# The output of a decoder step turned and stored in ten pieces, and one weight split moved in the last sample

## What was changed

The output is cut into ten pieces, one per block of tokens and half of the channels, in the order of `PIECES`. Four are turned ahead of unit 14 of gate1 (as before), three more between units 14 and 15, three at the end; PSUM has four banks for them in turn. ScalarE copies the pieces of `BY_ACT`, VectorE the others, each block of the prompt to its own place in SBUF and the samples' block to a slot of the weights' ring. SyncE, not ScalarE, issues one store for each piece and waits for all of them at the end. In the last slab of the last sample ScalarE splits one weight part ahead of the exponentials and one behind them, instead of two behind.

```diff
--- before.py
+++ after.py
@@ -319,9 +319,23 @@
         row_step = sem("row_step")
         a_hi, a_lo, x_done, sc_done = sem("a_hi"), sem("a_lo"), sem("x_done"), sem("sc_done")
         x_first, y_scaled = sem("x_first"), sem("y_scaled")
-        xg_done, y_out = sem("xg_done"), [sem("y_out0"), sem("y_out1")]
+        xg_done, y_out = sem("xg_done"), sem("y_out")
 
         SG = NS // 2 * (CW - 1)
+
+        PIECES = [(0, 0), (0, 1), (1, 0), (1, 1), (2, 0), (3, 0), (4, 0), (2, 1), (3, 1), (4, 1)]
+        BY_ACT = (0, 2, 4, 6, 7, 9)
+
+        def piece_place(n):
+
+            b, q = PIECES[n]
+            t0, width = tokens[b]
+            dst = yflat[0:width, b * D:(b + 1) * D] if b < 4 else RAW[0:width, RAW0["gate1"] % RING, 0:D]
+            return dst[:, q * 512:(q + 1) * 512], bank[4 + n % 4][0:width, 0:512]
+
+        def copied(n):
+
+            return (y_copied_a, BY_ACT.index(n) + 1) if n in BY_ACT else (y_copied_v, n - sum(a < n for a in BY_ACT) + 1)
 
         def half(t, m, h):
             return t[:, m, h * H:(h + 1) * H]
@@ -591,6 +605,12 @@
             mlp(1, "mlp1")
             ple(1, "ple1")
             dense("gate1", io["ple_gate"][1], KT, 256)
+            for n, (b, q) in enumerate(PIECES):
+                sp.wait_ge(*copied(n))
+                t0, width = tokens[b]
+                dst = io["y_prompt"][0, t0:t0 + width] if b < 4 else io["y_sample"].rearrange("s t c -> (s t) c")
+                sp.dma_start(dst[:, q * 512:(q + 1) * 512], piece_place(n)[0]).then_inc(y_out, 16)
+            sp.wait_ge(y_out, 16 * len(PIECES))
 
         STAGES, GATHER = ("sq", "acc"), ("R2", "root")
         scratch = flat["acc"]
@@ -1264,6 +1284,8 @@
 
             def slab(j, i, first, last):
 
+                if last:
+                    hi_next()
                 act.wait_ge(sm_step, SM("bias", j) + NSM * i)
                 nc.scalar.activation(SP, bank[2][:, 0:256], ACT.Exp, scale=SCALE, bias=nm(j), accum_out=col(PSUMS, j))\
                     .then_inc(exp_done, 1)
@@ -1274,7 +1296,7 @@
                     nc.scalar.activation(col(ALPHA, j), nm(j - 1), ACT.Exp, scale=-1.0, bias=nm(j))\
                         .then_inc(exp_done, 1)
                 if last:
-                    hi_next(2)
+                    hi_next()
                 else:
                     for c in KEY_A:
                         key(c, j + 1 + 4 * i)
@@ -1310,28 +1332,23 @@
             after_mixer("y1", "ff1")
             mlp(1)
             gate(1)
-            def output(b):
-                t0, n = tokens[b]
-                act.wait_ge(y_turned, 2 * b + 1)
-                if b >= 2:
-                    act.wait_ge(y_out[b % 2], 16 * (b // 2))
-                nc.scalar.activation(yflat[0:n, (b % 2) * D:(b % 2) * D + 512], bank[4 + 2 * (b % 2)][0:n, 0:512],
-                                     ACT.Copy).then_inc(y_copied_a, 1)
-                act.wait_ge(y_copied_a, b + 1)
-                act.wait_ge(y_copied_v, b + 1)
-                dst = io["y_prompt"][0, t0:t0 + n] if b < 4 else io["y_sample"].rearrange("s t c -> (s t) c")
-                act.dma_start(dst, yflat[0:n, (b % 2) * D:(b % 2) * D + D]).then_inc(y_out[b % 2], 16)
+            def output(n):
+                act.wait_ge(y_turned, n + 1)
+                if PIECES[n][0] == 4:
+                    act.wait_ge(lo_done, PART0[DENSE0["gate1"] + 1])
+                dst, src = piece_place(n)
+                nc.scalar.activation(dst, src, ACT.Copy).then_inc(y_copied_a, 1)
 
             sigmoid(1, 12)
             sigmoid(1, 13)
             output(0)
-            output(1)
+            output(2)
             sigmoid(1, 14)
+            output(4)
+            output(6)
             sigmoid(1, 15)
-            for b in range(2, 5):
-                output(b)
-            act.wait_ge(y_out[0], 16 * 3)
-            act.wait_ge(y_out[1], 16 * 2)
+            output(7)
+            output(9)
             act.wait_ge(kv_out, 32 * 5)
             for q in state_out_sem:
                 act.wait_ge(q, 16 * KT)
@@ -2316,19 +2333,17 @@
             mlp(1)
             gate(1, 2, 14)
 
-            def output(b):
-                n = tokens[b][1]
-                dve.wait_ge(y_turned, 2 * b + 2)
-                if b >= 2:
-                    dve.wait_ge(y_out[b % 2], 16 * (b // 2))
-                nc.vector.tensor_copy(yflat[0:n, (b % 2) * D + 512:(b % 2) * D + D], bank[5 + 2 * (b % 2)][0:n, 0:512])\
-                    .then_inc(y_copied_v, 1)
-
-            output(0)
+            def output(n):
+                dve.wait_ge(y_turned, n + 1)
+                dst, src = piece_place(n)
+                nc.vector.tensor_copy(dst, src).then_inc(y_copied_v, 1)
+
             output(1)
-            gate(1, 14, 16)
-            for b in range(2, 5):
-                output(b)
+            output(3)
+            gate(1, 14, 15)
+            output(5)
+            gate(1, 15, 16)
+            output(8)
 
 
         @block.tensor
@@ -3025,23 +3040,26 @@
             mlp(1)
             product("gate1", "g1", 0, 14)
 
-            def turn_output(b):
-                t0, n = tokens[b]
-                for q in range(2):
-                    if b >= 2:
-                        pe.wait_ge(y_copied_v if q else y_copied_a, b - 1)
-                    for m in range(4):
-                        ins = nc.tensor.transpose(bank[4 + 2 * (b % 2) + q][0:n, m * P:(m + 1) * P],
-                                                  X[:, 4 * q + m, t0:t0 + n], ident[:, :])
-                    ins.then_inc(y_turned, 1)
+            def turn_output(n):
+                b, q = PIECES[n]
+                t0, width = tokens[b]
+                if n >= 4:
+                    pe.wait_ge(*copied(n - 4))
+                for m in range(4):
+                    ins = nc.tensor.transpose(bank[4 + n % 4][0:width, m * P:(m + 1) * P],
+                                              X[:, 4 * q + m, t0:t0 + width], ident[:, :])
+                ins.then_inc(y_turned, 1)
 
             pe.wait_ge(xg_done, XG(1, 0, KT - 1))
-            turn_output(0)
-            turn_output(1)
-            product("gate1", "g1", 14, 16)
+            for n in range(4):
+                turn_output(n)
+            product("gate1", "g1", 14, 15)
+            for n in range(4, 7):
+                turn_output(n)
+            product("gate1", "g1", 15, 16)
             pe.wait_ge(xg_done, 32)
-            for b in range(2, 5):
-                turn_output(b)
+            for n in range(7, 10):
+                turn_output(n)
 
 
 # ---- launch: one core; inputs and outputs as the reference has them ----
```

## The program it belongs to

```python
q_lat, q_rope = mla_query(h, pos, W['w_dq'][j], W['q_norm'][j], W['w_uq'][j], W['w_uk'])
if past_c is None:
    o_lat = prompt_attention(q_lat, q_rope, c_kv, k_rope, pos)
else:
    o_lat = sample_attention(q_lat, q_rope, past_c, past_kr, c_kv, k_rope)
m = mla_output(o_lat, W['w_uv'], W['w_o'][j])
...
x = x + rms_norm(m, W['norm_mix_post'][i])
h = rms_norm(x, W['norm_ff_pre'][i])
x = x + rms_norm(sq_relu_mlp(h, W['w_up'][i], W['w_down'][i]), W['norm_ff_post'][i])
x = x + jax.nn.sigmoid(x @ W['ple_gate'][i]) * (ple[i] @ W['ple_proj'][i])
```

## The kernel as it stood

| | |
|---|---|
| median of three runs | 1873.3 us |
| the profiled execution's own time | 1873.54 us |
| its span | 1871.6 us |
| mean granted clock of TensorE, share of full speed | 0.975 |
| PE busy | 1758.9 us (94%) |
| DVE / ACT / POOL busy | 910.2 / 737.4 / 966.1 us |
| share of PE in the chain that ended last | 38% |

### Its profile

One profiled execution on the slowest core, in us unless ns is written; L12 is line 12 of the kernel. 1 busy time (PEld: TensorE's weight loads), 2 busy tenths in 40 slices (PEclk: granted clock), 3 DMA queues, 4 the chain that ended last, 5 costly groups with the idle time before them and its releaser, 6 DMA issues. The chain is left out here.

```text
span 1871.6 us, 33460 instructions
## 1 busy us (share of the span) xinstructions
PE 1758.9 (94%) x12376; PEld 1585.5 (85%) x12376; DVE 910.2 (49%) x2226; ACT 737.4 (39%) x1451; POOL 966.1 (52%) x744
## 2 busy tenths in 40 slices
PE   7996899999999989989999899999989999999988
PEld 6995799988999989979766566666979999999988
DVE  5896799944224356653454444444252222222293
ACT  5555444454454444532232333333342222222332
POOL 4993799966898865674210000002545445555542
PEclk9997999999999999989999899999989999999999
DMA  7321355533445441323002055555312222212201
GB/s 212 97 86 46 129 164 170 168 131 130 140 154 180 143 128 25 103 51 108 30 1 77 26 158 150 172 151 187 129 62 76 88 90 90 90 67 81 77 23 51
DMA packets 183289, 198.55 MB, mean 106 GB/s; under 512 B 32985, under 2 KB 138035, under 8 KB 183170
## 3 DMA queue, kind: packets, MB, share of 16 engines
q1 hardware_dynamic: 178414, 191.92, 33.0%
q10 hardware_dynamic: 4756, 5.04, 0.8%
HBM read 192.14 MB, written 4.79 MB: 105 GB/s over the span
## 5 line engine op out<-in xcount | busy, mean ns | idle before, releaser
L1350 POOL TENSOR_TENSOR WL<-RAW,WH 128x1024 fp32r<-128x1024 f32 (+2 forms) x281 | 592.0, 2115 | 266.2 <-ACT WH L674 264.7
L2339 PE MATMUL bank<-AH,WH 128*128 128x288 f32 x2112 | 641.6, 304 | 48.2 <-DVE AL L1603 17.4
L2340 PE MATMUL bank<-AL,WH 128*128 128x288 f32 x2112 | 630.4, 298 | 0.0
L2341 PE MATMUL bank<-AH,WL 128*128 128x288 f32 x2112 | 629.8, 298 | 0.0
L2339 PEld LDWEIGHTS bank<-AH,WH 128*128 128x128 f32 x2112 | 404.2, 191 | 62.0 <-DVE AL L1603 19.8
L2340 PEld LDWEIGHTS bank<-AL,WH 128*128 128x128 f32 x2112 | 404.8, 192 | 1.0
L2341 PEld LDWEIGHTS bank<-AH,WL 128*128 128x128 f32 x2112 | 404.4, 191 | 0.0
L674 ACT ACTIVATE WH<-RAW 128x1024 fp32r<-128x1024 f32 (+1 forms) x283 | 293.6, 1044 | 268.5 <-PE bank L2341 268.5
L2339 PE MATMUL bank<-BH,WH 128*128 128x288 f32 (+1 forms) x1120 | 336.8, 301 | 13.7 <-DVE S L1656 4.1
L2341 PE MATMUL bank<-BH,WL 128*128 128x288 f32 (+1 forms) x1120 | 333.5, 298 | 0.0
L2340 PE MATMUL bank<-BL,WH 128*128 128x288 f32 (+1 forms) x1120 | 333.5, 298 | 0.0
(11 more groups left out here) (276 smaller groups left out, 2113.2 us busy)
## 6 DMA issues: line engine op xcount, KB each, us to landing
RAW<-in_w_up SPq DMA_DIRECT2D x48, 1024.0 KB, 5.5
RAW<-in_w_down SPq DMA_DIRECT2D x48, 1024.0 KB, 5.0
RAW<-in_cache_kv_latent SPq DMA_DIRECT2D x128, 256.0 KB, 2.8
RAW<-in_conv_pw SPq DMA_DIRECT2D x16, 512.0 KB, 7.8
RAW<-in_conv_pw SPq DMA_DIRECT2D x8, 1024.0 KB, 4.9
RAW<-in_ple_gate SPq DMA_DIRECT2D x8, 1024.0 KB, 5.0
RAW<-in_cache_k_rope SPq DMA_DIRECT2D x128, 32.0 KB, 2.8
RAW<-in_w_o SPq DMA_DIRECT2D x4, 1024.0 KB, 6.1
```

The source lines that it names most:

```text
L1350: nc.gpsimd.tensor_tensor(dst, src, hi, ALU.subtract).then_inc(lo_done, 1)
L2339: nc.tensor.matmul(out, wh, xh, start=first, stop=False)
L2340: nc.tensor.matmul(out, wh, xl, start=False, stop=False)
L2341: return nc.tensor.matmul(out, wl, xh, start=False, stop=last)
```

## On the chip

New time over old: 0.9963, so close to no change.

The changed kernel takes 1867.9 us and the kernel before, measured beside it, 1874.1 us (medians of 11 runs each; the three runs given above are among those of the kernel before): a ratio of 0.9963 with a 95% interval of 0.995 to 0.9977, that is about 6.9 us less, between 4.3 and 9.4 us. The prediction was 2.7 us less. The profiled execution of the changed kernel took 1869.81 us, its span is 1867.8 us, and TensorE's mean granted clock is 0.976.

A forecast was written before the change was run, and what follows sets the result against it. The prediction took TensorE and the engines that feed it to set the pace in both stretches. It summed 0.9 us at the split and 1.8 us at the end to 2.7 us of 1873.3: 1870.6 us, between 1869.3 and 1872.0.

The forecast's parts named there:

- The split costs the exponential nothing and brings the next step 0.9 us forward.: Last sample: one weight split fits ScalarE's idle 2.65 us, so the copy of the probabilities starts about 0.9 us earlier.
- the way to slower: Last sample: weights land only at 1298.3, exponential 1.7 us later, copy 1.2 us; 1875.9 us; slower by over 0.2%: 0.03.
- I expect the 0.9 us to reach the end.: From the last sample on: TensorE has its next products behind it, so the 0.9 us arrives at the kernel's end.
- The wait for the store goes, which with a shorter last part gives 1.8 us at the end.: Output's end: with own buffers no piece waits for a store; the span ends near 1869.8, 1.8 us earlier.
- X, the stream that is turned, comes 1.4 us later for the last turns and the last copy ends 2.0 us after that.: Output's end: X delayed 1.4 us to about 1864.3; twelve turns to 1865.7, one copy to 1866.3.
- With the same again: Output's end: last copy to span's end takes 3.5 us for issue, store and end, as in the kernel before.
- The move of twelve turns only trades places.: Output: moving twelve of 24 turns ahead of the last unit in itself gains nothing.
- The sum and the range.: Whole kernel: 0.9 + 1.8 = 2.7 us less, so 1870.6 us, between 1869.3 and 1872.0.

## Afterwards

### Why the kernel is 6.9 us faster and not 2.7

The main cause of what was missed is TensorE's clock at its pause ahead of the last MLP, some 65 us behind the moved split. Moving one weight split ahead of the exponentials brought TensorE 0.94 us forward, and with that the low stretch of the granted clock at this pause shrank from 10.2 to 3.4 us, which gave 2.1 us more (low is half speed, 1.2 GHz of 2.4). Of the 5.6 us that the two traces show behind the last exponential, 2.5 are the end of the output, 0.9 the split itself and 2.1 the clock; the timed 6.9 us has these 5.6 inside its interval. With the split moved alone the kernel was faster by 0.21% (0.12 to 0.30%), 3.9 us, with 3.05 us of it in the trace. With the changed kernel put back by 0.9 us of extra turns the long stretch returned and the extra turns cost 3.1 us in the trace; the timed runs, 0.26% faster than the kernel before (0.16 to 0.35%), do not tell that from a cost of 0.9 us. With the kernel before put back by 2.4 us of extra turns the short stretch came, and the time was 0.03% above before (from 0.07% below to 0.12% above) for all the added work. In the traces with the short stretch the clock fell 0.3 to 0.4 us before TensorE resumed, in those with the long one 1.3 to 1.4 us. Measured from the last exponential, the fall itself hardly moved: in six of the eight traces, with the split moved or not, it came 66.1 to 66.2 us behind it. What the split moved is the end of the pause, from 67.5 to 66.6 us behind the exponential. (The other two falls came at 65.2 us, with three output pieces turned late, and at 69.7 us, with the kernel before put back by 2.4 us.) Why the fall stands so steady was not tried.

- *The split costs the exponential nothing and brings the next step 0.9 us forward.* Right: 0.94 us, and ScalarE still waited 1.70 us ahead of the exponential. The wait for weights that the prediction gave as the way to slower did not come; that rival was also priced too high, as by the prediction's own rows an exponential 1.7 us later with one split of 1.0 us behind it, in place of two, puts the copy 0.7 us later and not 1.2.
- *"I expect the 0.9 us to reach the end."* This is the step that failed, by being too small. It took TensorE as a queue of work behind which a shift arrives as it is. It arrived as 0.94 + 2.1 = 3.1 us in two of the three traces that had the moved split and no added turns; in the third, which turned three output pieces late and whose clock had gone otherwise ahead of the samples, only 0.94 arrived, though its code is the same up to the pause and far behind it. The timed runs point the same way: the mean granted clock of the span was 0.975 or more in 10 of 11 runs of the changed kernel and 10 of 11 with the split alone, but in 6 of 12 with the three pieces late and 6 of 35 of the kernel before. So the 2.1 us are the likelier case and no sure part of the change; to meet them was luck, as no step of the prediction looked at the clock.
- *The wait for the store goes, which with a shorter last part gives 1.8 us at the end.* The mechanism was right. The stretch from the first turn to the end fell from 18.5 to 16.0 us, 2.5 us; with nothing changed but a buffer of its own for each block it fell to 17.3 us, so the wait for the store is 1.2 us of it.
- *X, the stream that is turned, comes 1.4 us later for the last turns and the last copy ends 2.0 us after that.* Measured 1.3 us later, counted from the first turn, and 2.15 us. Right.
- *"With the same again" from the last copy to the end, 3.5 us.* This term was mis-sized: 2.77 us (1867.8 - 1865.03), 0.76 less. The last store has 128 KB in place of 256; the DMA view of the end gives the issue to landing. The kernel before:

```profile
out_y_prompt<-Y ACTq DMA_DIRECT2D x4, 512.0 KB, 2.8
out_y_sample<-Y ACTq DMA_DIRECT2D x1, 256.0 KB, 2.9
```

The changed kernel, the median of its two sample pieces:

```profile
out_y_sample<-RAW SPq DMA_DIRECT2D x2, 128.0 KB, 2.3
```

Whether the size or the queue makes those 0.6 us was not tried apart. The Trainium skill, "DMA: Bandwidth & Descriptors", in the section "Anatomy of one DMA — SWDGE (gpsimd) path", puts the time of a DMA issued by GpSimd at about 2 us that do not depend on its size and a part that goes with the bytes; the stores here are issued by ScalarE and SyncE. The traces agree in part: half the bytes took 2.3 us, not half of 2.9, but in the kernel before the prompt's stores of 512 KB landed in 2.8 us, no later than the samples' 256 KB.
- *The move of twelve turns only trades places.* True of turns and copies, not of the stores: with the three early pieces turned behind the last unit, the last store was issued 0.46 us after its copy in place of 0.07, and the stretch was 16.7 us in place of 16.0.
- *The sum and the range.* The sum of 0.9 and 1.8 us was short by the clock's 2.1 and by 0.7 at the end. 3.1 us at the split and 2.5 at the end are 5.6 us, inside the measured 4.3 to 9.4. With the output alone the kernel was faster by 0.07% (from 0.17% faster to 0.03% slower), with the split alone by 0.21%: together 0.28%, and 0.37% was measured for both, so the parts add up within their intervals. The range of 1869.3 to 1872.0 was too narrow besides: the start of these kernels, alike in all but for the early split, ended anywhere between 1295.7 and 1300.1 us, and eight runs of the kernel before beside the changed one spread from 1868.1 to 1880.6 us.

### What to carry to other kernels

A saving ahead of a pause of TensorE need not arrive as it is: look in the windows view at the granted clock around the next pause, in more than one execution, and allow for a low stretch that comes out short or long. Add a small delay ahead of the pause, once to the changed kernel and once to the kernel before, to tell such a shift against the clock from an effect of the change. At the end of a kernel, price the last store by its own size and issue, not by the row of a larger store, and spread the stores so that the last one finds its queue free.

### What the runs showed of the hardware that was not expected

The same pause of 4.8 us was met by a low stretch of the clock of 10.2 us in five of eight traces and of 3.4 us in three, about 2 us apart in time. Added work made the short one come (23 turns in the kernel before) and go (8 turns in the changed kernel). The Trainium skill, "TensorE: Matmul & The Clock Gate", in the section "What's actually happening", says that the gate goes by TensorE's recent activity and that its step does not start anew with a kernel, so that the same kernel meets it at different points. The runs here agree in part. Two kernels with the same code up to the pause got 3.4 and 10.2 us, and a shift of 0.9 us turned the one into the other. But the meeting is not a matter of chance alone: in six of eight traces the clock fell 66.1 to 66.2 us behind the last exponential, so that a shift of 0.9 us ahead of the pause could pass from one side to the other in more than one execution.
